# A two-layer hybrid decoder step: layers written out, page-number reads and eight products at other places

### What does this kernel compute?

```
# modulated RMSNorm; its factors come from the condition vectors c and w_mod
h = rmsnorm(x) * (1 + scale_1) + shift_1
z, xbc, dt, hq, hf, hi, hg, qd, kvd, krr, lx, ly, gl = split(h @ w_in)   # gl: 4 * 1024 gate columns
y_a = state-space mixer (SSD)      # conv, chunked scan, gate z, rmsnorm; new state to o_ssm
y_b = HGRN2 mixer                  # chunkwise scan with forget gates
y_c = latent attention             # the prompt on itself; each request on 1024 cached keys in
                                   # pages of 128, found through page_table, and on its own tokens
y_d = gated linear recurrence      # conv, block-diagonal gates, scan
merged = sum_n sigmoid(gl_n) * (y_n @ w_branch_n)
x = x + gate_1 * (merged @ w_out)
h = rmsnorm(x) * (1 + scale_2) + shift_2
x = x + gate_2 * hier_moe(h)       # top-1 of 4 groups, then top-2 of its 8 experts
```

### What was edited?

1. The loop over the layers is written out: `for l in range(DEPTH)`, in Python. Every tensor gets the layer's number in its name (`K.tile`). All addresses that hang on the layer are constants. Page DMAs keep a register, the page number.
2. In the last layer the next layer's modulation is left out: eight loads of 1 MB, 64 L103 records, the copies, the turn and two DVE operations. Its down slots 2 to 5 are loaded in the merge stage where the panels were.
3. ACT's page-number reads stand after the copies of the tiles 24 to 31.
4. SP's reads for pair 3 stand at the end of the prompt's stage, behind the 32 others.
5. Eight filler products a layer move: two fewer for each of the four pairs in the cache stage, eight more at the end of the state-space stage, with a tile load and a copy more there and two copies fewer in the cache stage.

```diff
@@ projection_stage, ACT
-                    if n >= NDENSE - NPAGE:
+                    if 24 <= n < 24 + NPAGE:
                         for pair in (1, 2):
-                            K.value_pages[pair] += page_numbers(K, act, pair, slice(n - NDENSE + NPAGE, n - NDENSE + NPAGE + 1))
+                            K.value_pages[pair] += page_numbers(K, act, pair, slice(n - 24, n - 23))
@@ ssd_stage, SP, PE and ACT
             sp.dma_start(K.d["o_ssm"][l], hout[:, :, :, :]).then_inc(s("ssm_stored"), 16)
-            F.load(sp, 1)
+            F.load(sp, 2)
             sp.wait_ge(s("ssm_stored"), 16)
...
             sum_over_partitions(K, pe, K.ps[:, 0, 0:T], [zs[:, q, :] for q in range(4)]).then_inc(s("ssd_ss"), 1)
-            F.products(pe, 8)
+            F.products(pe, 16)
...
-            F.copy(act, 2)
+            F.copy(act, 3)
@@ mla_prompt_stage, SP
             F.load(sp, 4)
-            for pair in (1, 2):
+            for pair in range(1, NB // 2):
                 A.pages[pair] = page_numbers(K, sp, pair)
@@ mla_sample_stage, SP, PE and ACT
                     load_keys(K, sp, l, g, A.pages[n], A.keys)
-                if n == 1:
-                    A.pages[PAIRS - 1] = page_numbers(K, sp, PAIRS - 1)
...
                 turn(n, 0)
-                F.products(pe, 5)
+                F.products(pe, 3)
                 value(n, 0)
...
-                if n:
+                if n % 2:
                     F.copy(act)
@@ merge_stage, SP
-            after = DEPTH - 1 - l
-            sp.dma_start(K.cols[:, :], K.d["cols"][after]).then_inc(s("cols_loaded"), 16)
+            if not K.last:
+                sp.dma_start(K.cols[:, :], K.d["cols"][l + 1]).then_inc(s("cols_loaded"), 16)
...
                 if n < SL + 2:
                     load_down(K, sp, l, slice(n - SL, n - SL + 1), n - SL, R.w_down)
+                elif n < SL + 6 and K.last:
+                    load_down(K, sp, l, slice(n - SL, n - SL + 1), n - SL, R.w_down)
                 elif n < SL + 6:
-                    load_next_mod(K, sp, after, *other_mod_panels(R)[n - SL - 2])
+                    load_next_mod(K, sp, l + 1, *other_mod_panels(R)[n - SL - 2])
@@ router_norm_stage, PE
-            for k, panel in first_mod_panels(wb):
+            for k, panel in () if K.last else first_mod_panels(wb):
@@ router_stage, SP (PE, ACT and DVE leave out their parts in the same way)
-            sp.wait_ge(s("mod_done"), 1)
-            for j in range(2, SLOTS):
-                load_down(K, sp, l, slice(j, j + 1), j, R.w_down)
+            if not K.last:
+                sp.wait_ge(s("mod_done"), 1)
+                for j in range(2, SLOTS):
+                    load_down(K, sp, l, slice(j, j + 1), j, R.w_down)
@@ the kernel's main part
-        with nc.Fori(0, DEPTH) as l:
+        for l in range(DEPTH):
+            K.layer, K.last = l, l == DEPTH - 1
```

More of the change, by code:

```diff
@@ L259, in router_norm_stage @@
     nc, s = K.nc, K.sem
-    with nc.sbuf_tensor("n2_rstd_row", [P, T], F32) as rstd, nc.Block(no_gpsimd_drain=True) as block:
+    with K.tile("n2_rstd_row", [P, T], F32) as rstd, nc.Block(no_gpsimd_drain=True) as block:
         @block.scalar
@@ L324, in projection_stage @@
     dtt = wmod[0:NH, 2, 1024:1024 + 3 * T].rearrange("p (q t) -> p q t", q=3)
-    with (nc.sbuf_tensor("conv_in", [P, 10, NB, 3], F32) as cin, nc.sbuf_tensor("conv_out", [P, 10, NREQ, 3], F32) as cout,
-          nc.sbuf_tensor("work", [P, 12 * T], F32) as work, nc.sbuf_tensor("hg_lb", [P, 4, 4], F32) as lb,
+    with (K.tile("conv_in", [P, 10, NB, 3], F32) as cin, K.tile("conv_out", [P, 10, NREQ, 3], F32) as cout,
+          K.tile("work", [P, 12 * T], F32) as work, K.tile("hg_lb", [P, 4, 4], F32) as lb,
           nc.Block(no_gpsimd_drain=True) as block):
@@ L1376, in mla_prompt_stage @@
     pT = flat[:, MH * SEQ:2 * MH * SEQ].rearrange("p (j h q) -> p j h q", j=2, h=MH)
-    with nc.sbuf_tensor("pr_stat", [P, 4, 4, 4], F32) as st, nc.Block(no_gpsimd_drain=True) as block:
+    with K.tile("pr_stat", [P, 4, 4, 4], F32) as st, nc.Block(no_gpsimd_drain=True) as block:
         p = (pT[:, 1], p_all)
@@ L1809, in out_bank @@
         return 1 + m % 7
-    with nc.sbuf_tensor("mg_tmp", [P, 2, T], F32) as tmp, nc.Block(no_gpsimd_drain=True) as block:
+    with K.tile("mg_tmp", [P, 2, T], F32) as tmp, nc.Block(no_gpsimd_drain=True) as block:
         @block.sync
@@ L1835, in _ @@
                 load_expert(K, sp, l, slice(j, j + 1), j)
-            for i in range(4):
-                sp.wait_ge(s("mg_tile"), 34 + 2 * i)
-                load_next_mod(K, sp, after, *first_mod_panels(wb)[i])
+            if not K.last:
+                for i in range(4):
+                    sp.wait_ge(s("mg_tile"), 34 + 2 * i)
+                    load_next_mod(K, sp, l + 1, *first_mod_panels(wb)[i])
         @block.tensor
@@ L1954, in _ @@
             mm.then_inc(s("rt_logits"), 1)
[L1955 to L1958, removed]
+            if not K.last:
+                for k, panel in other_mod_panels(R):
+                    pe.wait_ge(s(f"mod_loaded{k}"), 16)
+                    mm = mod_product(K, pe, 2, K.silu_c[:, k, :], panel, False, k == KD - 1)
+                mm.then_inc(s("mod_done"), 1)
             turn_h(1)
             turn_h(2)
-            pe.wait_ge(s("mod_rows_copied"), 1)
-            mod_turn(K, pe, rows, 0, 1).then_inc(s("mod_turned"), 1)
+            if not K.last:
+                pe.wait_ge(s("mod_rows_copied"), 1)
+                mod_turn(K, pe, rows, 0, 1).then_inc(s("mod_turned"), 1)
             pe.wait_ge(s("rt_sel"), 1)
@@ L2011, in _ @@
             v.tensor_tensor(sel[:, 2], sel[:, 0], sel[:, 1], ALU.add).then_inc(s("rt_sel"), 1)
-            dve.wait_ge(s("cols_loaded"), 16)
-            dve.wait_ge(s("mod_turned"), 1)
-            link(mod_add_bias(K, 1, 0))
-            norm_gain(K, 0, C_N1)
+            if not K.last:
+                dve.wait_ge(s("cols_loaded"), 16)
+                dve.wait_ge(s("mod_turned"), 1)
+                link(mod_add_bias(K, 1, 0))
+                norm_gain(K, 0, C_N1)
             link(v.memset(R.pos[:, :, :], -1.0))
@@ L2045, in _ @@
             store_h(0)
-            act.wait_ge(s("mod_rows_cleared"), 1)
-            act.wait_ge(s("mod_done"), 1)
-            mod_rows_on_scalar(K, rows, 2).then_inc(s("mod_rows_copied"), 1)
+            if not K.last:
+                act.wait_ge(s("mod_rows_cleared"), 1)
+                act.wait_ge(s("mod_done"), 1)
+                mod_rows_on_scalar(K, rows, 2).then_inc(s("mod_rows_copied"), 1)
             store_h(1)
@@ L2277, in features @@
             "p (k t) -> p k t", k=KD)
-    with nc.sbuf_tensor("u_cb_tmp", [P, 2, KD, P], F32) as tmp, nc.Block(no_gpsimd_drain=True) as block:
+    with K.tile("u_cb_tmp", [P, 2, KD, P], F32) as tmp, nc.Block(no_gpsimd_drain=True) as block:
         @block.sync
@@ L2452, in build @@
         K.sem, K.lsem = sem, layer_sems.get
+        K.tile = lambda name, shape, dt=F32, **where: nc.sbuf_tensor(f"{name}_{K.layer}", shape, dt, **where)
         K.ps = ctx.enter_context(nc.psum_tensor("ps", [P, 8, 512], F32))
@@ L2509, in build @@
                     mla_project_stage(K, l, A, F)
[L2510 to L2512 removed]
+                    with (K.tile("page_keys", [P, 2, NPAGE, KEY_ROW], F32) as keys,
+                          K.tile("page_values", [P, 2, NPAGE, 256], F32) as values,
+                          K.tile("sa_qr", [P, 3, NB * NSAMP], F32) as qr):
                         A.keys, A.values = keys, values
```

54 lines of the change are left out of this document (26 added, 28 removed).

### What does the profiler show before the change?

How to read it: one execution, slowest core, us unless ns; L and a number is a source line. 1 busy time by engine, 2 the same in 40 slices (tenths; PEclk the granted TensorE clock), 3 DMA queues, 4 the chain that set the end, 5 groups by cost and what they waited for, 6 DMA issues and landing times. The chain is left out here.

```text
span 2015.0 us, 23222 instructions
## 1 busy us (share of the span) xinstructions
PE 1803.4 (89%) x8438; PEld 1081.8 (54%) x8438; DVE 757.4 (38%) x1559; ACT 374.5 (19%) x585; POOL 84.2 (4%) x89
## 2 busy tenths in 40 slices
PE   5999999988989978998589999999898999799883
PEld 2666666755656644433256666576574576443332
DVE  2252345656433342211225133566562242432114
ACT  1113111223212031111011311121331201211101
POOL 0000000000000001111000000000000000011100
PEclk7999898998999989999789998999999999799996
DMA  8566322341476947999555653223335677599992
GB/s 317 180 230 202 133 63 99 109 145 56 133 221 255 375 182 311 422 422 422 217 186 188 233 167 105 99 74 110 112 121 175 216 272 287 198 423 424 421 416 80
DMA packets 108571, 443.27 MB, mean 220 GB/s; under 512 B 19555, under 2 KB 54787, under 8 KB 80291
## 3 DMA queue, kind: packets, MB, share of 16 engines
q1 hardware_dynamic: 86242, 415.39, 55.0%
q10 hardware_dynamic: 12992, 15.81, 2.4%
q0 software_dynamic: 9216, 10.51, 1.5%
HBM read 435.88 MB, written 28.84 MB: 231 GB/s over the span
## 5 line engine op out<-in xcount | busy, mean ns | idle before, releaser
L372 PE MATMUL ps<-s_proj_and_h,w_in_tiles 128*128 128x320 f32 x1280 | 354.7, 438 | 15.5 <-DVE s_proj_and_h L235 15.5
L372 PEld LDWEIGHTS ps<-s_proj_and_h,w_in_tiles 128*128 128x128 f32 x1280 | 244.0, 192 | 130.4 <-issue 24.4
L187 PE MATMUL ps<-s_proj_and_h,w_in_tiles 128*128 128x320 f32 x960 | 300.1, 461 | 13.7 <-ACT s_proj_and_h L197 5.9
L2163 PE MATMUL ps<-s_proj_and_h,t_ex_xf 128*64 128x512 f32 x1024 | 238.9, 621 | 25.2 <-DMA s_proj_and_h<-w_gate_up 23.5
L187 PEld LDWEIGHTS ps<-s_proj_and_h,w_in_tiles 128*128 128x128 f32 x960 | 187.5, 202 | 105.1 <-issue 45.3
L2163 PEld LDWEIGHTS ps<-s_proj_and_h,t_ex_xf 128*64 128x64 f32 x1024 | 81.8, 143 | 178.3 <-issue 178.3
L1857 PE MATMUL ps<-s_proj_and_h,w_merge 128*128 128x320 f32 x512 | 138.3, 433 | 3.8 <-PEq L1755 3.8
L1857 PEld LDWEIGHTS ps<-s_proj_and_h,w_merge 128*128 128x128 f32 x512 | 97.1, 190 | 45.1 <-issue 4.9
L2187 PE MATMUL ps<-w_down_slots,t_ex_hf 128*64 128x512 f32 x512 | 116.9, 598 | 2.5 <-DVE t_ex_hf L2234 1.0
L2232 DVE TENSOR_TENSOR t_ex_hid<-t_ex_hid,ps 128x256 f32<-128x256 f32 x32 | 13.5, 421 | 241.8 <-ACT t_ex_hid L2258 241.8
L1862 PE MATMUL ps<-s_proj_and_h,w_merge 128*128 128x320 f32 x256 | 71.3, 433 | 2.6 <-issue 2.6
(11 more groups left out here) (457 smaller groups left out, 2076.2 us busy)
## 6 DMA issues: line engine op xcount, KB each, us to landing
s_proj_and_h<-w_gate_up SPq DMA_DIRECT2D x64, 2048.0 KB, 21.9
w_in_tiles<-w_in SPq DMA_DIRECT2D x140, 512.0 KB, 3.5
w_down_slots<-w_down SPq DMA_DIRECT2D x64, 1024.0 KB, 22.1
w_mod_panels<-w_mod SPq DMA_DIRECT2D x32, 1024.0 KB, 7.5
page_keys<-pages_k SPq DMA_DIRECT2D x128, 144.0 KB, 2.6
w_merge<-w_branch SPq DMA_DIRECT2D x16, 1024.0 KB, 5.1
s_proj_and_h<-w_mod SPq DMA_DIRECT2D x8, 1024.0 KB, 16.5
page_values<-pages_v SPq DMA_DIRECT2D x64, 128.0 KB, 2.3
```

What stands on the lines that cost most here:

```text
L187: mm = pe.matmul(K.ps[:, self.BANKS[i % 2], 0:T], self.win[:, j, k, :], K.h[:, k, :], start=(k == 0), stop=(k == KD - 1))
L372: mm = pe.matmul(K.ps[:, n % BANKS, 0:T], win[:, j, k, :], K.h[:, k, :], start=(k == 0), stop=(k == KD - 1))
L2163: mm = pe.matmul(K.ps[rows, GU, :], xf[:, k, rows], K.gate_up[:, j, k, :], start=(k == 0), stop=(k == KD - 1))
```

### How fast was the old version?

| | us |
|---|---|
| median of 3 runs | 2007.49 (2006.58 to 2013.93) |
| the profiled execution, its own time | 2016.86 |
| its span in the trace | 2015.0 |
| TensorE busy | 1803.4 |
| DVE busy | 757.4 |
| ACT busy | 374.5 |

### Did it help?

Faster: a run takes 1.6% less time than it did.

The changed kernel takes 1975.19 us (median of 4 runs, 1972.33 to 1977.56) against 2007.03 us for the kernel before (4 runs); the ratio is 0.9835, 95% interval 0.9806 to 0.9865. In a later series, on another chip, it took 1973.22 us (6 runs) against 2014.04 us (11 runs, 2005.48 to 2024.7), ratio 0.9802 (0.9770 to 0.9834). The forecast was 1980 us, in a range of 1965 to 1998. One kernel's executions lie up to 20 us apart, so what single steps did is read from the traces, in which a step shows to a tenth of a microsecond.

The account below looks back on a forecast made before the run. TensorE, busy 89% of the span, was taken as the bound. Per layer -7.3 us, twice -14.6; cache stage -9.4, loop -2.7, tail -0.6: -27.3 us, from a median of 2007.49 to 1980 us, range 1965 to 1998.

Parts of the forecast that it names:

- The projection's end: End of the projection, per layer: gap 1.9 us shorter, half clock behind it 4.2; together -6.1 (ends -1.9 and -8.3).
- The state-space stage's end: Its end, per layer: added products cost 1.6 us, half clock behind goes, up to 4.5; -2.9 (ends -2.9 and +1.6).
- The prompt's stage: Its end, per layer: SP's added reads +2.9 us, half clock behind +2.6; +5.5 (ends +2.3 and +7.2).
- The cache stage: Cache stage: waits for page keys go, -9.4 us for two layers; two products fewer a pair, -3.8 a layer.
- The loop: Branch back from layer 1 to layer 2 goes: -2.7 us, once.
- The last layer's tail: Last layer, once: possible half clock at L284 +1.2 to +4.4, earlier gather some 3 us back; -0.6 (ends -3.5 and +2).
- (1): Rival: clock falls anyway behind projection and state-space stage, 1997.5 us; at one of them, 1988; chance 0.22 for both.
- (2): Rival: clock stays full everywhere, also at the prompt's end; 10.8 us less, 1969 us; chance 0.13.
- (3): Rival: cache-stage pages stay late, half of the stall remains and cover is lost; 1989 us; chance 0.12.
- (4): Rival: written-out code makes stage-entry branches miss, 2.7 us at some 26 boundaries; 2050 us; chance 0.03.
- (5): Rival: ACT's reads hold up TensorE at tiles 24 to 31; some 1997 us at half; chance 0.03.
- the signs named: Included: no L1614 wait for page keys above 1 us; wait before the cache stage's first product at 4 to 5 us.

Follow-up runs that it names:

- experiment 1: Kernel before with only ACT's page-number reads moved to after tiles 24 to 31; 1994.81 us, ratio to before 0.9908.
- experiment 2: Changed kernel plus unused reads behind ACT's last projection copy (layers 1/2: four/two, then one/three); 1989.12 and 1987.07 us, one execution each.
- experiment 3: Kernel before with only the filler products moved from the cache stage to the state-space stage's end; 2004.68 us, ratio to before 0.9952.
- experiment 4: Changed kernel with the eight filler products a layer back in the cache stage; 1986.53 us, ratio to before 0.9885.
- experiment 8: Kernel before with only its layer loop written out, second layer's modulation kept on unused weights; 2012.96 us, ratio to before 1.0004.

### Why was the prediction right?

The forecast was 27.3 us of gain, the upper rows of the table come to 40.8, and the two measured ratios to 33 and 40. Range, direction and the paths were right; two terms were mis-sized, and both err the same way, by 13 us together. That the first median came within 5 us of 1980 is in part luck: the medians of that series are 32 us apart where the traces are 44.4 apart, and in the second series they are 41 apart.

- **The projection's end.** The gap came as worked out. The clock was taken at two thirds of 6.4 us as a hedge between rows. It stays whole (experiments 1 and 2), and there was more than the 6.4: the work of the first 16.5 us behind the gap takes 5.9 us less (6.1 in layer 2), and a second piece of half clock further on in the stage, which I had not looked for, goes as well (some 1.6 us). 7.2 us more in two layers. The step that failed was the compromise: in these windows the granted clock is one of two levels, and two thirds of a fall was never one of the outcomes. Its reason, that the small transposes leave TensorE lightly used, does not agree with the earlier trace rows either, where TensorE is busy for 13.0 of 13.5 us. The second piece, before:

```profile
269.80:273.40 3.60, 3.60 (x9) 1.84 (x9) 1.34 (x5) 0.58 (x1) 0.00 (x0) 0.53 0.00 0
```

It hangs less firmly on the gap than the first: it is also there behind a short one in layer 1 of experiment 1 and in layer 2 with two reads.

- **The state-space stage's end.** +1.4 and -4.0 against +1.6 and -4.5. Right, and shown by both directions of the edit (experiments 3 and 4).
- **The prompt's stage.** Mechanism right, size not: SP ends it now, but 1.5 us later instead of 2.9, and the half clock came in layer 2 alone (+2.2). The failed step is the sum of SP's work. SP's 32 page DMAs and its tile loads took 18.6 us (481.49 to 500.04) where they took 20.7 before, 2.2 us less. Of this 1.7 are cheaper issues, inside the bound of 0.4 to 2.0 though above what I took, and 0.5 is one tile load that the change moves to another stage (three took 1.37 us, two take 0.90), which the term left out. The 48 reads behind them took 0.56 us each, 0.6 us less in all than at 0.57. As for the clock, layer 1 kept it behind 2.96 us, where the same gap ahead of the small transposes loses it: I had no row for that. In layer 2 TensorE came to the end earlier and waited 4.38 us, and it fell.
- **The cache stage.** -17.0 forecast, -17.1 found, stall and products. The terms are not independent, though. Alone, the products gave 2.2 us in two layers (experiment 3), with the keys early 5.9 (experiment 4), against the 7.6 that I gave them. That leaves 11.2 for the stall against 9.4. The sum was right for the whole change only because both edits were in it.
- **The loop.** -2.7 against -3.0; it was written out of the trace's own 3.77 us. The Trainium skill's page "Advanced Engine Details and Errata", section "Control Flow Timing", has some 108 ns for a compare-and-branch. This loop's end cost 3.0 us, nearly thirty times that, and the measurement decides. No run shows what it is spent on.
- **The last layer's tail.** -0.6 against -1.1, with the three parts as told: half clock for L284 (6.50 us instead of 4.55), 1.0 us in the router's stage, where L1971 and its neighbours now come behind 4.6 us of idle time and at half clock, and the gather 3.8 us sooner.

Of the rivals, (1), the clock falling anyway, is out by experiment 1; (2), the clock staying everywhere, came true in layer 1 and not in layer 2; (3), late pages, is out, since TensorE waits for pair 2's keys in neither layer any more; (4) and (5) are out, (4) by the boundaries of experiment 8, (5) since ACT's copies at tiles 24 to 31 cost the projection nothing in experiment 1 (its length fell by 2.5 and 2.1 us). Two of the signs named came only in part: the gap ahead of the cache stage reached 4 to 5 us in layer 2 alone, and one wait for page keys is above 1 us (1.21), though for pair 1's.

### What carries over to other kernels?

A wait of a few microseconds at a boundary can be worth several times its length, because the clock falls behind it: in this kernel 2 us of reads cost 8 to 10. How long the wait may be differs from boundary to boundary and has to be read from the traces. Look first for the boundary that some engine's small leftover work holds open, and move that work under a long stage on the engine or to a stage where its engine idles; check what the new place's stage is bound by, since reads moved from one stage's middle to the end of another cost 6.7 us there and nothing one stage earlier. Work in front of a wait for a late transfer is free, so edits that remove both are only worth their sum together.

### What did the runs show of the hardware?

- A read of a page number into a register costs SP's sequencer 0.56 to 0.57 us (16, 32 or 48 in a row), and on ACT four behind a last copy lengthen the boundary by 2.96 - 0.88 = 2.1 us, 0.52 each.
- With the same work behind it, TensorE keeps its full clock over an idle gap of 1.08 or 1.60 us and drops to the half for 13.5 us after 2.14 or 2.96 us, costing 6 to 8 us. Ahead of the L187 products, at the end of the prompt's stage, it kept the full clock over gaps of up to 2.96 us and lost it over 3.23 us and more.
- The end of the hardware loop over the layers cost 3.0 us once.
- Eleven executions of the kernel before in one series spread from 2005.5 to 2024.7 us.
